# Reading the next expert's rows back with 128 partitions

**Trace summary.** How to read it: one execution, slowest core, us unless ns; L and a number is a source line. 1 busy time by engine, 2 the same in 40 slices (tenths; PEclk the granted TensorE clock), 3 DMA queues, 4 the chain that set the end, 5 groups by cost and what they waited for, 6 DMA issues and landing times.

```text
span 1510.1 us, 32384 instructions
## 1 busy us (share of the span) xinstructions
PE 1422.0 (94%) x14685; PEld 884.3 (59%) x14685; DVE 483.1 (32%) x702; ACT 346.0 (23%) x504; POOL 102.3 (7%) x128
## 2 busy tenths in 40 slices
PE   5999999999999999799997999999999999999766
PEld 4898889999888988535533235335335335345122
DVE  4875685555568668411000010010010020010021
ACT  4545754333454566200000000000000000000000
POOL 5512000010022000300000000000000000000100
PEclk8999999999999999999999999999999999999999
DMA  9545455655545328799999999999999999999996
GB/s 292 186 156 135 131 195 196 237 187 194 183 152 177 130 93 311 300 353 409 419 387 418 420 383 418 419 387 417 419 383 418 419 388 418 403 389 417 409 418 244
DMA packets 134590, 468.47 MB, mean 310 GB/s; under 512 B 10128, under 2 KB 66480, under 8 KB 105776
## 3 DMA queue, kind: packets, MB, share of 16 engines
q1 hardware_dynamic: 131088, 456.05, 79.0%
q0 software_dynamic: 2176, 6.29, 1.8%
q10 hardware_dynamic: 1184, 4.00, 0.7%
HBM read 460.54 MB, written 9.05 MB: 311 GB/s over the span
## 4 chain that ended last, share of the span: by engine, by line
PE 54%; SPq 27%; DMA 11%; DVE 4%; issue 2%; POOL 1%; ACT 1%; DVEq 0%; ACTq 0%; POOLq 0%
SPq L616 15%; PE bank L1780 12%; PE bank L1474 11%; SPq L621 10%; PE bank L1475 10%; PE bank L1476 10%; PE bank L1802 7%; DMA w_slot<-in_moe_w_gu 7%; DMA w_slot<-in_moe_w_down 2%; SPq L661 2%; DMA w_hi<-in_moe_w_down 1%; DMA w_slot<-in_w_in 1%; PE bank L1510 1%; PE bank L1539 1%; DVE w_slot_lo L515 1%
## 5 line engine op out<-in xcount | busy, mean ns | idle before, releaser
L1780 PE MATMUL bank<-w_slot,a 128*32 128x512 f32 (+1 forms) x4928 | 474.1, 540 | 26.9 <-DMA w_slot<-in_moe_w_gu 25.9
L1780 PEld LDWEIGHTS bank<-w_slot,a 128*32 128x32 f32 x4928 | 159.8, 110 | 335.9 <-issue 262.7
L515 DVE TENSOR_TENSOR w_slot_lo<-w_slot,w_hi_lo 128x2048 fp32r<-128x2048 f32 (+1 forms) x93 | 212.3, 2290 | 111.7 <-ACT w_hi_lo L508 111.0
L508 ACT CAST w_hi_lo<-w_slot 128x2048 fp32r<-128x2048 f32 (+1 forms) x93 | 173.9, 1876 | 131.3 <-PE bank L1476 117.4
L1381 DVE TENSOR_TENSOR a<-a,bank 128x512 f32<-128x512 f32 (+1 forms) x16 | 9.9, 621 | 561.2 <-PE bank L1780 561.2
L1802 PE MATMUL bank<-w_slot,b 128*32 128x256 f32 x2816 | 158.2, 380 | 11.3 <-DMA w_slot<-in_moe_w_down 11.2
L1802 PEld LDWEIGHTS bank<-w_slot,b 128*32 128x32 f32 x2816 | 89.8, 110 | 78.5 <-DMA w_slot<-in_moe_w_down 24.2
L1474 PE MATMUL bank<-w_hi_lo,a_lo 128*128 128x512 f32 x312 | 125.0, 401 | 11.0 <-DVE w_slot_lo L515 5.3
L1474 PE MATMUL bank<-b_lo,w_hi_lo 128*128 128x256 f32 x448 | 127.2, 284 | 0.5 <-DVE b_lo L1075 0.5
L1475 PE MATMUL bank<-b_lo,w_hi_lo 128*128 128x256 f32 x448 | 127.1, 284 | 0.0
L1476 PE MATMUL bank<-b_lo,w_slot_lo 128*128 128x256 f32 x448 | 127.0, 284 | 0.0
(11 more groups left out here) (196 smaller groups left out, 1255.2 us busy)
## 6 DMA issues: line engine op xcount, KB each, us to landing
w_slot<-in_moe_w_gu SPq DMA_DIRECT2D x112, 1024.0 KB, 26.3
w_slot<-in_moe_w_gu SPq DMA_DIRECT2D x112, 768.0 KB, 19.8
w_slot<-in_moe_w_down SPq DMA_DIRECT2D x80, 1024.0 KB, 24.3
w_slot<-in_w_in SPq DMA_DIRECT2D x44, 1024.0 KB, 5.1
w_slot<-in_ffn_w_gu SPq DMA_DIRECT2D x22, 1024.0 KB, 5.1
w_hi<-in_moe_w_gu SPq DMA_DIRECT2D x16, 1024.0 KB, 26.8
w_slot<-in_moe_w_down SPq DMA_DIRECT2D x32, 512.0 KB, 24.2
w_hi<-in_moe_w_down SPq DMA_DIRECT2D x16, 1024.0 KB, 22.2
```

Source lines behind the costliest of these rows:

```text
L508: nc.scalar.copy(hi_slot[n % HI_RING][:, 0:WIDTH[n]], raw[:, 0:WIDTH[n]]).then_inc(hi_ready, 1)
L515: eng.tensor_tensor(lo, raw, hi, ALU.subtract).then_inc(lo_ready, 1)
L1780: last = nc.tensor.matmul(bank[first_bank + b][s * TOKENS:(s + 1) * TOKENS, 0:width], pickedT[:, c, b * TOKENS:(b + 1) * TOKENS], w[:, s * ...
```

**Old kernel.**

- time, median of 3 runs: 1518.14 us (1510.34, 1518.14, 1519.67)
- profiled execution: its span, beside which no other time of it is kept: 1510.1 us
- PE busy: 1422.0 us (94%)
- DVE busy: 483.1 us (32%)
- ACT busy: 346.0 us (23%)
- bytes moved by DMA: 468.47 MB, mean 310 GB/s
- chain that ended last: PE 54%, SPq 27%, DMA 11%, DVE 4%

**Computes.**

```python
def swiglu(h, w_gu, w_down):
    gu = h @ w_gu
    g, u = jnp.split(gu, 2, axis=-1)
    return (jax.nn.silu(g) * u) @ w_down

def moe_swiglu(h, w_router, w_gu, w_down):
    ...
    top_val, top_idx = lax.top_k(logits, TOP_K)
    top_w = jax.nn.softmax(top_val, axis=-1)
    gates = jnp.sum(jax.nn.one_hot(top_idx, N_EXPERTS, dtype=jnp.float32) * top_w[..., None], axis=1)
    ...
    for e in range(N_EXPERTS):
        out = out + gates[:, e:e + 1] * swiglu(ht, w_gu[e], w_down[e])
    return out.reshape(b, s, d)
```

**Patch.** The read of the next expert's rows always takes 128 rows into 128 partitions, from the first row of the expert's part on; the rows behind the expert's places belong to the next part or to the spare rows, and the transposes leave them out as before. The read for the last position reaches past row 768 (`NO_ROW`), so the first 128 spare rows are filled with zeros too, by one more store in the dense layer, and the scatter waits for four stores in place of three.

```diff
-        picked = a_raw[0:SLOTS, 0:D_MODEL]
+        picked = a_raw[:, 0:D_MODEL]
...
                 sp.wait_ge(dispatched, 16 * 2 * BLOCKS)
                 sp.wait_ge(picked_done, item * 2 + 2)
-                n = CAPS[item + 1]
-                sp.dma_start(picked[0:n, :], by_expert(picked_rows)[item + 1][0:n, :]).then_inc(picked_loaded, 16)
+                row = (item + 1) * ROWS
+                sp.dma_start(picked, picked_rows[row:row + P, :]).then_inc(picked_loaded, 16)
...
-            pool.wait_ge(rows_zeroed, 16 * 3)
+            pool.wait_ge(rows_zeroed, 16 * 4)
...
+                        if layer == 0 and s == 6:
+                            act.dma_start(picked_rows[NO_ROW:NO_ROW + P, :], constants[:, C_ZERO:C_END]).then_inc(rows_zeroed, 16)
```

**Forecast.** The prediction took the stream of weights through full DMA engines to bind the expert layer; 21 us given back by seven reads less 2.9 us for extra bytes made 18 us off 1518, so 1500 us, between 1489 and 1524.

**Effect.** New time over old: 0.9908, so faster.

The changed kernel takes 1498.92 us (median of 4 runs, 1497.41 to 1500.52) against 1515.66 us of the kernel before (median of 4 runs, 1510.34 to 1519.67). The medians differ by 16.7 us, a quotient of 0.9890. The ratio on record is 0.9908, with a 95% interval of 0.9887 to 0.9930, in which that quotient lies: 13.9 us of 1515.66, between 10.6 and 17.1. The spans of the two profiled executions are 1510.1 and 1498.7 us.

What follows compares the result with a forecast made beforehand.

Steps and rivals of the forecast that it cites:

- the narrow form of the read: Expert layer, read of the next expert's rows into 96 or 64 partitions: inferred cause of 3.0 us lost behind each read.
- the forecast's comparison with tiles that fill all 128: Transfers of w_out, also 4 KB contiguous rows but filling 128 partitions, land 1024 KB in 5.0 us, on a less crowded queue.
- The rival: Small scratch tensor as source makes each row slow: 3.95 us for 96 rows become 5.3 for 128, time 1530 us.
- The store of zeros: New store in the dense layer, behind other DMA work that does not bind there: counted as nothing.
- 7 x 3.0: Seven reads in the expert layer each give back 3.0 us if the wide form runs like a weight tile: 21 us.
- 2.9 us for more bytes: Wider reads bring 128 KB more for five and 256 KB for two, 1152 KB together, at 412 GB/s.
- the loss comes out at the end nearly in full: Expert layer: the weight stream binds, so time taken from the full DMA engines shows nearly in full at the end.
- The level: Whole kernel: the forecast of 1500 us was 18 us off a starting time of 1518 us.

**Why the prediction was right, and where it was too large.**

**The cause.** The changed kernel is faster (1498.92 against 1515.66 us, ratio 0.9908) because its reads of the next expert's rows write the two halves of the partitions, 0 to 63 and 64 to 127, evenly, and so no longer hold up the stream of weights: behind the read at 868 us the stream falls to 268, 274 and 282 GB/s in the kernel before, and stays at 410 to 420 in the kernel after.

The forecast said that the narrow form of the read, 96 or 64 partitions in place of 128, and not its bytes or its source, holds up the stream. That is shown, but "narrow" was not quite the fault: what costs is that the rows are written more to one half of the partitions than to the other. With 64 rows read into partitions 0 to 63 the kernel took 1507.17 us, a ratio to the kernel before of 0.9975; with the same 64 rows put into every second partition it took 1491.52 us, 0.9862. Put into partitions 32 to 95, half of them on each side, they gave 0.9873; into 64 to 127, 0.9985. Fewer than 128 partitions are no fault in themselves, which the forecast's comparison with tiles that fill all 128 could not tell. That 96 partitions, 64 below and 32 above, cost as the 64 do is measured (3.0 us behind a read of either kind). That it is the 64 in the lower half that set this is only argued from the two being equal: 96 partitions with 48 in each half were not run.

The Trainium skill's page SBUF — State Buffer, section Door 1: The DMA port swizzle, says that bit 6 of the partition number chooses one of a cluster's two ports, so that partitions 0 to 63 have eight of the sixteen. By that rule the trace agrees: the block from 32 to 95, which crosses that bit, left 304 packets of the weights over 290 ns, the block from 0 to 63 left 1601.

**The rival.** It was that the source, a small scratch tensor, makes every row slow, which would have given 1530 us. It falls: the 96 rows of the narrow read, from the same addresses but into 128 partitions, gave a ratio of 0.9884 (0.9839 to 0.9929).

**The store.** The store of zeros that the change adds was counted as nothing. Alone it gave a ratio of 1.0011 (0.9990 to 1.0032).

**The size.** The forecast was 18 us off, 7 x 3.0 less 2.9 us for more bytes; measured are 13.9 us (10.6 to 17.1). The step that was too large is that the loss comes out at the end nearly in full for all seven reads. It does for six. At the same packets of the weights, the kernel after gains 2.4, 2.8, 2.4, 2.3, 3.3 and 1.7 us on the kernel before with the second to the seventh read, 15.0 together, where the forecast's terms for these six give 15.8 (five times 3.0 less 0.3 us for 128 KB, and for the last, which was 64 wide, 3.0 less 0.6). The 3.0 us itself holds: with reads of the 384 KB of the 96 rows, spread over 128 partitions, these six gained 2.9 us each.

The first read gains nothing (-0.5 us), for which the forecast counted 2.4. TensorE is busy for 101.6 of the 101.6 us between this read and the next in both kernels and never waits for weights, so the DMA engines are not what binds there. The trace before showed this already: TensorE had no gap in any window of 3 us from 655 to 691 us.

Of the gain in the stream the two profiled executions keep 11.4 us. The one after came into the expert layer 2.1 us later, and its final store landed 1.1 us later; both differ from run to run and have nothing to do with the reads. Cut at the issues of the reads the same saving looks uneven (0.0, 1.3, 3.5, 3.1, 1.3, 3.5 and 0.8 us), mostly for where the cuts fall and, in the last, for that store.

**The level.** 1500 us was set out from 1518 us; the kernel before came to 1515.66 us with the fourth run. It is luck, then, that the time of 1498.92 us was met more closely than the saving was.

**What to carry to other kernels.**

In a stretch where the DMA engines are full, count a transfer by what the stream around it loses, not by its bytes: windows of a few us over the GB/s column, at a DMA share that stays full, show it, and the lengths of the packets confirm it. Small loads that run among large ones are best spread evenly over both halves of the partitions: here all 128, every second one, and a block across partition 64 all removed the dip, and the 128 KB more in a read, some 0.3 us at 418 GB/s, cost less than the 2.9 us of the dip. Before adding up such losses, check in each stretch whether the consumer waits for the stream at all. And compare two traces at the same piece of the stream, not at the times at which something was issued.

**What the runs showed of the hardware that was not expected.**

A read of 256 KB into one half of the partitions holds the stream of the other transfers up by some 3.0 us, though at 418 GB/s its own bytes need 0.63 us (262,144 B / 418 GB/s). A read of 384 KB into 96 partitions costs the same, while 256 KB put evenly into both halves leave no dip. The DMA engines show as full throughout (1.00 to 1.04 in the dip of the run with partitions 0 to 63) while they move 294 to 332 GB/s: a full DMA share is no proof of full throughput.
